# Encoder block on eight cores: last weight unit in three parts, square roots with scale and bias, left store on ScalarE's queue, new order of steps and transfers

### Which function is being tuned?

```python
# one layer, x (1, 512, 1024) for each of two groups, mem (1, 256, 1024)
u = rms_norm(x, norm_mix); proj = u @ w_in
q, k, v, z, xbc, dt_raw, gate_raw = split(proj)
y_attn = windowed_gqa(q, k, v, sink) @ w_br_attn
y_ssm = ssd_branch(xbc, z, dt_raw, ...) @ w_br_ssm     # conv of 5 taps, scans both ways, gated rms_norm
x = x + (gates[..., :1024] * y_attn + gates[..., 1024:] * y_ssm) @ w_out
x = x + cross_attention(x, mem, ...)                   # 4 heads
u = rms_norm(x, norm_ffn); gu = u @ w_gate_up
x = x + (silu(gu[..., :2816]) * gu[..., 2816:]) @ w_down
return rms_norm(x, norm_final)
```

### Which lines change?

The last unit's product runs in three parts, 512, 256 and 256 columns wide. The two right parts go to banks of their own (4 and 5), as the right half's older sum, in bank 3, is closed one unit earlier and added to the residual ahead. The sums of the parts' squares meet in the bias of the last square root. All other roots of the norms take scale 1/n and the bias EPS, which drops VectorE's small operation ahead of each. The store of the left half is issued by ScalarE. And the lists of all engines are in a new order, transfers included; the amount of work is otherwise the same. Shown are the functions that change and parts of the new order (the rest of the lists changes in the same manner).

```diff
+LAST_PARTS = (slice(0, BANK), slice(BANK, BANK + 256), slice(BANK + 256, D))
...
-    def store_result(n):
-        sp.wait_ge(sem["right_scaled" if n else "left_scaled"], 1)
-        c = slice(n * BANK, (n + 1) * BANK)
+    def store_right():
+        sp.wait_ge(sem["right_scaled"], 1)
+        c = slice(BANK, D)
         sp.dma_start(dram["y"][:, c], m.xn[:, c]).then_inc(sem["y_stored"], 16)
 
     tokens(0)
+    load_identity()
+    load_token_gain()
     tokens(1)
-    load_identity()
     first_half()
-    load_token_gain()
     tokens(2)
+    load_taps()
     tokens(3)
     unit("x", 0, 0)
     unit("x", 0, 1)
-    load_step_weights()
     unit("q", 0, 0)
-    load_taps()
+    load_rows()
     load_constants()
     unit("q", 1, 0)
-    load_rows()
+    load_step_weights()
     unit("q", 0, 1)
     unit("q", 1, 1)
-    load_reach()
     unit("bc", 0)
     unit("z", 0, 0)
...
-    def rows_of(u, kt, hi, lo, bank, first, last):
+    def rows_of(u, kt, hi, lo, bank, first, last, right_ends=False):
-                         w.parts(u, i * D + n * BANK, i * D + (n + 1) * BANK), first and i == 0, last and i == 1)
+                         w.parts(u, i * D + n * BANK, i * D + (n + 1) * BANK), first and i == 0, (last or right_ends and n == 1) and i == 1)
...
+    def last_down():
+
+        pe.wait_ge(sem["h_lo"], FFN_STEPS)
+        u, j = U["down", FFN_STEPS - 1], (FFN_STEPS - 1) % 2
+        w.wait(pe, u)
+        for bank, c in zip((2, 4, 5), LAST_PARTS):
+            a, b = c.start, c.stop
+            for i in range(2):
+                mm = product(pe, ps[:, bank, 0:b - a], (m.ht_hi[:, j, i], m.ht_lo[:, j, i]),
+                             w.parts(u, i * D + a, i * D + b), bank > 3 and i == 0, i == 1)
+            mm.then_inc(sem["w_used" if b == D else "half_done"], 1)
+
     def down(j):
         pe.wait_ge(sem["h_lo"], j + 1)
-        rows_of(U["down", j], 0, m.ht_hi[:, j % 2], m.ht_lo[:, j % 2], 2, j == 0, j == FFN_STEPS - 1)
+        rows_of(U["down", j], 0, m.ht_hi[:, j % 2], m.ht_lo[:, j % 2], 2, j == 0, False, j == FFN_STEPS - 2)
 
...
+    def root(to, squares, signal, n=D, offset=None):
+
+        act.activation(to, squares, ACT.Sqrt, scale=1.0 / n, bias=m.ss[:, 1, 15:16] if offset is None else offset).then_inc(sem[signal], 1)
+
     def token_root(s):
-        act.wait_ge(sem["x_mean"], s + 1)
-        copy(m.ss[:, 2, s:s + 1], m.ss[:, 1, s:s + 1], "x_root", func=ACT.Sqrt)
+        act.wait_ge(sem["x_sq"], s + 1)
+        root(m.ss[:, 2, s:s + 1], m.ss[:, 0, s:s + 1], "x_root")
 
     def high_tokens(half, kt):
 
...
-        act.activation(m.ss[:, 1, 14:15], m.ss[:, 0, 14:15], ACT.Sqrt)
+        act.activation(m.ss[:, 1, 14:15], m.ss[:, 1, 15:16], ACT.Sqrt)
...
-    def own_root(norm, a, b):
-        act.wait_ge(sem["n_mean"], norm + 1)
-        copy(m.ss[:, 2, 8 + a:8 + b], m.ss[:, 1, 8 + a:8 + b], "n_root", func=ACT.Sqrt)
-
     def memory_root():
-        own_root(0, 0, MB)
+        act.wait_ge(sem["mem_sq"], 1)
+        act.wait_ge(sem["w_hi_ready"], U["mem",] + 1)
+        root(m.ss[:, 2, 8:8 + MB], m.ss[:, 0, 8:8 + MB], "n_root")
 
     def branch_root():
-        act.wait_ge(sem["y_mean"], 1)
-        copy(m.ss[:, 2, 7:8], m.ss[:, 1, 7:8], "y_root", func=ACT.Sqrt)
+        act.wait_ge(sem["y_sum"], 1)
+        root(m.ss[:, 2, 7:8], m.ss[:, 1, 6:7], "y_root", 2 * D)
 
     def high_memory(t, n):
         high(("mem", t, n), m.mem_hi[:, 4 * n:4 * n + 4, t * P:(t + 1) * P])
         act.activation(m.sq_own, m.resid, ACT.Square, accum_out=m.ss[:, 0, 9 + norm:10 + norm]).then_inc(sem["n_sq"], 1)
...
 
     def last_squares(n):
         act.wait_ge(sem["added"], 5 + n)
-        c = slice(n * BANK, (n + 1) * BANK)
-        act.activation(m.sq_own[:, c], m.resid[:, c], ACT.Square, accum_out=m.ss[:, 0, 14 + n:15 + n]).then_inc(sem["n_sq"], 1)
+        c = LAST_PARTS[n]
+        to = m.ss[:, 1, 13:14] if n == 1 else m.ss[:, 0, 14 + n // 2:15 + n // 2]
+        act.activation(m.sq_own[:, c], m.resid[:, c], ACT.Square, accum_out=to).then_inc(sem["n_sq"], 1)
 
     def last_root():
-        own_root(3, 6, 7)
+
+        act.wait_ge(sem["n_sq"], 5)
+        act.wait_ge(sem["n_left"], 2)
+        root(m.ss[:, 2, 14:15], m.ss[:, 0, 15:16], "n_root", offset=m.ss[:, 1, 14:15])
 
     def last_scale():
 
         act.wait_ge(sem["n_rstd"], 4)
         act.wait_ge(sem["xg_ready"], 1)
         copy(m.xn[:, 0:BANK], m.xn[:, 0:BANK], "left_scaled", scale=m.ss[:, 0, 14:15])
+
+    def store_left():
+        act.wait_ge(sem["left_scaled"], 1)
+        act.dma_start(dram["y"][:, 0:BANK], m.xn[:, 0:BANK]).then_inc(sem["y_stored"], 16)
 
     load_roots()
...
-    unit("gu", 9, 1)
     unit("down", 7)
     unit("gu", 10, 0)
     hidden(8)
     unit("gu", 10, 1)
     silu_hidden(9)
     unit("down", 8)
+    hidden(9)
     unit("down", 9)
     silu_hidden(10)
-    hidden(9)
     unit("down", 10)
+    load_roots_again()
     hidden(10)
-    load_roots_again()
     last_squares(0)
     last_squares(1)
+    last_squares(2)
     last_root()
     last_scale()
+    store_left()
 
 
 def gpsimd_program(pool, m, sem, w):
...
     def add_ffn(n):
-        add_to_resid(("down", FFN_STEPS - 1), 4, 2, 3, n)
-
-    def resid_mean(norm):
-        mean_of(norm, norm + 1, norm + 2)
+        if n == 2:
+            dve.wait_ge(sem["w_used"], U["down", FFN_STEPS - 1] + 1)
+        else:
+            dve.wait_ge(sem["half_done"], 6 + n)
+        c = LAST_PARTS[n]
+        dve.tensor_tensor(m.resid[:, c], m.resid[:, c], ps[:, (2, 4, 5)[n], 0:c.stop - c.start], ALU.add).then_inc(sem["added"], 1)
+
+    def add_right_before():
+        dve.wait_ge(sem["w_used"], U["down", FFN_STEPS - 2] + 1)
+        c = slice(BANK, D)
+        chain(dve.tensor_tensor(m.resid[:, c], m.resid[:, c], ps[:, 3], ALU.add))
 
...
+    def left_mean():
+        dve.wait_ge(sem["n_sq"], 3)
+        dve.tensor_scalar(m.ss[:, 1, 12:13], m.ss[:, 0, 14:15], 1.0 / D, EPS, ALU.mult, ALU.add).then_inc(sem["n_left"], 1)
+
+    def middle_mean():
+        dve.wait_ge(sem["n_sq"], 4)
+        dve.wait_ge(sem["n_left"], 1)
+        dve.scalar_tensor_tensor(m.ss[:, 1, 14:15], m.ss[:, 1, 13:14], 1.0 / D, m.ss[:, 1, 12:13], ALU.mult, ALU.add).then_inc(sem["n_left"], 1)
+
     def last_norm():
         norm, c = 3, slice(14, 15)
-        dve.wait_ge(sem["n_sq"], 4)
-        chain(dve.tensor_tensor(m.ss[:, 0, c], m.ss[:, 0, c], m.ss[:, 0, 15:16], ALU.add))
-        dve.tensor_scalar(m.ss[:, 1, c], m.ss[:, 0, c], 1.0 / D, EPS, ALU.mult, ALU.add).then_inc(sem["n_mean"], 1)
         dve.wait_ge(sem["n_root"], norm + 1)
         dve.reciprocal(m.ss[:, 0, c], m.ss[:, 2, c]).then_inc(sem["n_rstd"], 1)
         dve.wait_ge(sem["n_rstd"], norm + 1)
-        dve.wait_ge(sem["xg_ready"], 2)
+        dve.wait_ge(sem["xg_ready"], 3)
         h = slice(BANK, D)
         dve.tensor_scalar(m.xn[:, h], m.xn[:, h], m.ss[:, 0, c], None, ALU.mult).then_inc(sem["right_scaled"], 1)
 
-    token_mean(0)
     scale_tokens(0)
-    token_mean(1)
     scale_tokens(1)
...
+    add_right_before()
     add_ffn(0)
+    add_ffn(1)
     last_gain(0)
-    add_ffn(1)
+    add_ffn(2)
+    left_mean()
+    middle_mean()
     last_gain(1)
+    last_gain(2)
     last_norm()
 
 
...
     turn_hidden(0)
     gate_up(2, 0)
     gate_up(2, 1)
+    turn_hidden(1)
     down(0)
     gate_up(3, 0)
-    turn_hidden(1)
+    gate_up(3, 1)
     turn_hidden(2)
-    gate_up(3, 1)
     down(1)
     gate_up(4, 0)
     gate_up(4, 1)
-    turn_hidden(3)
     down(2)
     gate_up(5, 0)
+    turn_hidden(3)
     gate_up(5, 1)
+    down(3)
     turn_hidden(4)
-    down(3)
     gate_up(6, 0)
     gate_up(6, 1)
     down(4)
+    gate_up(7, 0)
     turn_hidden(5)
-    gate_up(7, 0)
     gate_up(7, 1)
     down(5)
+    gate_up(8, 0)
     turn_hidden(6)
-    gate_up(8, 0)
-    turn_hidden(7)
...
```

More of the change, by code:

```diff
@@ L546, in sync_program @@
     unit("mem")
+    load_memory_gain()
     unit("mk", 0)
     unit("mk", 1)
+    unit("mk", 2)
     unit("mk", 3)
-    unit("mk", 2)
     unit("wa", 0)
+    unit("wa", 2)
+    unit("wa", 1)
+    load_gain("g_cross", 0)
+    unit("wa", 3)
+    unit("wo", 0)
     unit("mv", 0)
+    unit("wo", 1)
+    unit("wo", 2)
+    unit("mv", 1)
     load_resid()
[L554 to L558, removed]
     unit("wo", 3)
-    unit("mv", 1)
-    unit("wo", 2)
-    load_gain("g_cross", 0)
+    unit("wq", 0)
     unit("wq", 1)
     unit("wq", 2)
-    unit("wq", 0)
+    unit("mv", 2)
     unit("wq", 3)
-    unit("mv", 2)
     unit("mv", 3)
     unit("wc", 1)
+    unit("wc", 2)
+    unit("gu", 0, 0)
     unit("wc", 0)
-    unit("gu", 0, 0)
+    load_gain("g_ffn", 2)
     unit("gu", 0, 1)
-    load_gain("g_ffn", 2)
-    unit("wc", 2)
     unit("gu", 3, 1)
     unit("wc", 3)
-    unit("down", 1)
[L578 to L583, removed]
+    unit("gu", 2, 0)
+    unit("down", 0)
+    unit("gu", 1, 0)
+    unit("gu", 1, 1)
+    unit("down", 2)
+    unit("gu", 3, 0)
+    unit("gu", 2, 1)
+    unit("gu", 4, 0)
+    unit("down", 1)
+    unit("gu", 5, 1)
```

(285 more changed lines are left out.)

355 lines of the change are left out of this document (159 added, 196 removed).

### What did one profiled run look like?

One profiled execution on the slowest core, in us unless ns is written; L12 is line 12 of the kernel. 1 busy time (PEld: TensorE's weight loads), 2 busy tenths in 40 slices (PEclk: granted clock), 3 DMA queues, 4 the chain that ended last, 5 costly groups with the idle time before them and its releaser, 6 DMA issues.

```text
span 521.0 us, 6728 instructions; the slowest of 8 cores (514.3 to 521.0 us)
## 1 busy us (share of the span) xinstructions
PE 490.6 (94%) x2593; PEld 404.3 (78%) x2593; DVE 428.6 (82%) x477; ACT 349.6 (67%) x419; POOL 78.7 (15%) x78
## 2 busy tenths in 40 slices
PE   2899999899999999999999899999999989999995
PEld 2888887677777867888887688787889767888884
DVE  2689978698999969997998998697845878888985
ACT  3777877454676476656678868655776677777773
POOL 0113002353714135315400000000000000000000
PEclk9999999999999999999999999999999998999999
DMA  7955986609371961668599719489999999999911
GB/s 219 333 162 145 236 243 147 180 8 288 127 230 77 164 239 56 215 195 222 205 297 366 264 62 297 165 268 316 314 228 303 333 339 338 338 341 297 339 81 42
DMA packets 18672, 117.47 MB, mean 225 GB/s; under 512 B 2192, under 2 KB 2640, under 8 KB 5968
## 3 DMA queue, kind: packets, MB, share of 16 engines
q1 hardware_dynamic: 18640, 117.03, 71.3%
HBM read 116.47 MB, written 0.56 MB: 225 GB/s over the span
## 4 chain that ended last, share of the span: by engine, by line
PE 62%; DMA 17%; DVE 11%; ACT 5%; issue 2%; POOL 1%; SPq 1%; DVEq 0%; ACTq 0%
PE ps L378 18%; PE ps L382 17%; PE ps L381 17%; DMA work<-sums_dram 5%; DMA ring<-w_all_dram 5%; DVE ring L360 4%; DMA tokens<-w_all_dram 4%; DVE work L2076 2%; DMA late<-mem_dram 2%; ACT w_hi L354 1%; DMA work<-x_all_dram 1%; DVE work L2094 1%; PE ps L855 1%; PE ps L870 1%; PE ps L692 1%
## 5 line engine op out<-in xcount | busy, mean ns | idle before, releaser
L360 DVE TENSOR_TENSOR ring<-ring,w_hi 128x2048 fp32r<-128x2048 f32 x69 | 159.8, 2323 | 20.9 <-ACT w_hi L354 20.5
L354 ACT ACTIVATE w_hi<-ring 128x2048 fp32r<-128x2048 f32 x69 | 132.1, 1917 | 56.9 <-DMA ring<-w_all_dram 32.6
L378 PE MATMUL ps<-tokens,w_hi 128*128 128x512 f32 (+2 forms) x288 | 102.3, 355 | 4.1 <-DVE ring L360 2.2
L381 PE MATMUL ps<-tokens,w_hi 128*128 128x512 f32 (+2 forms) x288 | 98.6, 342 | 0.0
L382 PE MATMUL ps<-tokens,ring 128*128 128x512 f32 (+2 forms) x272 | 94.4, 347 | 0.0
L2076 DVE SCALAR_TENSOR_TENSOR work<-work,taps,work 128x512 f32<-128x512 f32 (+1 forms) x96 | 75.5, 787 | 5.2 <-POOL work L1863 1.0
L1235 ACT ACTIVATE work<-ps 128x512 f32<-128x512 f32 (+3 forms) x88 | 47.3, 552 | 45.0 <-PE ps L382 20.2
L378 PE MATMUL ps<-w_hi,work 128*128 128x512 f32 x164 | 66.2, 404 | 1.1 <-DVE work L1974 1.0
L378 PEld LDWEIGHTS ps<-tokens,w_hi 128*128 128x128 f32 x288 | 54.8, 190 | 14.1 <-issue 4.1
L382 PE MATMUL ps<-w_hi,work 128*128 128x512 f32 x164 | 65.0, 397 | 0.0
L381 PEld LDWEIGHTS ps<-tokens,w_hi 128*128 128x128 f32 x288 | 54.9, 190 | 7.1 <-issue 1.0
(11 more groups left out here) (210 smaller groups left out, 826.1 us busy)
## 6 DMA issues: line engine op xcount, KB each, us to landing
ring<-w_all_dram SPq DMA_DIRECT2D x69, 1024.0 KB, 8.5
late<-w_all_dram SPq DMA_DIRECT2D x14, 1024.0 KB, 10.8
tokens<-w_all_dram SPq DMA_DIRECT2D x11, 1024.0 KB, 12.3
work<-sums_dram SPq DMA_DIRECT2D x8, 512.0 KB, 11.2
work<-w_all_dram SPq DMA_DIRECT2D x4, 1024.0 KB, 16.5
work<-x_all_dram SPq DMA_DIRECT2D x4, 512.0 KB, 8.5
ring<-w_all_dram SPq DMA_DIRECT2D x2, 512.0 KB, 9.4
late<-g_ssm_dram SPq DMA_DIRECT2D x1, 1024.0 KB, 11.7
```

The lines of the kernel that those rows point to most:

```text
L354: act.activation(m.w_hi[:, u % NR_HI], m.raw[SLOT[u]], ACT.Copy).then_inc(sem["w_hi_ready"], 1)
L360: dve.tensor_tensor(m.w_lo[SLOT[u]], m.raw[SLOT[u]], m.w_hi[:, u % NR_HI].bitcast(F32), ALU.subtract).then_inc(sem["w_lo_dve"], 1)
L378: mm = pe.matmul(out, l_hi, r_hi, start=start, stop=False)
L381: pe.matmul(out, l_hi, r_lo, start=False, stop=False)
```

### How long did it take before?

| what | value |
|---|---|
| median of 3 runs | 522.68 us (522.66 to 524.4) |
| profiled execution, slowest core | 522.81 us, span 521.0 us |
| spans of the eight cores | 514.3 to 521.0 us |
| TensorE matmul busy | 490.6 us (94%) |
| VectorE, ScalarE, GpSimd busy | 428.6, 349.6, 78.7 us |
| HBM read | 116.47 MB, 225 GB/s over the span |

### What was expected?

The prediction took TensorE to bound the kernel, its matmuls busy for 490.6 of 521.0 us. Taking off tail, start and scattered idle time gave 522.7 - 0.6 - 0.3 - 1.4 = 520.4 us, range 516.5 to 523.6.

### Did it help?

Faster: a run takes 1.0% less time than it did.

The kernel after took 520.05 us (median of 5 runs; 518.69 to 520.05 us in three of them) against 522.72 us before: a ratio of 0.9896, interval 0.9852 to 0.994. The same kernel, run again (12 runs, beside 23 of the kernel before), gave 0.9943 (0.9918 to 0.9969), or 3.0 us. With more runs on both sides that is the better measure of the gain. The time is that of the slowest core, and the cores moved closer together: in the nine and 23 of these runs that the ratio uses, the span of the slowest core fell from 520.3 to 517.1 us in the mean, the mean of all eight from 516.0 to 514.6 us, and that of the fastest core rose from 511.0 to 512.5 us.

The account below looks back on a forecast made before the run.

Parts of the forecast that it names:

- scattered idle time: TensorE's idle time between first transposes and last matmul, some 14 us; one to two us net expected back, 1.4 us reckoned.
- The feed-forward hole: Feed-forward part, TensorE busy 8.31 of 10 us, then clock 0.83; filling it returns up to 1.7 us, about as much of clock.
- Tail, 0.6 us: Behind the last matmul: 0.2 us from the arithmetic and 0.4 us from issuing the last store earlier, together 0.6 us.
- the arithmetic: Tail: add shrinks from 0.68 to about 0.35 us, two one-element operations leave, VectorE's queue takes part back; 0.2 us gained.
- VectorE's left gain: Tail: the left half's gain of 0.69 us stands ahead of the last add in VectorE's queue, taking back part of the saving.
- the two small operations and the two half-size gains: Tail: two operations of 0.15 us and two half-size gains stand ahead of the reciprocal in VectorE's queue, taking back saving.
- Two stores on two queues: Tail: stores no longer queue on one engine, where two took 0.82 us; the last is issued 0.4 us earlier.
- Start, 0.3 us: Kernel start: each missing small VectorE operation saves about 0.2 us, 0.3 us in all.
- The way to the slower side: New order opens a hole ahead of a late unit, clock falls: 3.4 us lost, 0.9 gained, 525.2 us; slower has chance 0.13.

### Why was the prediction right, and which step of it was mis-sized?

The prediction said 520.4 us, range 516.5 to 523.6; 520.05 us was measured, and a ratio of 0.9943 (0.9918 to 0.9969) when the changed kernel ran again, 3.0 us. The sign and the size held, the size in part by luck: 1.4 of the 2.3 us forecast stood for scattered idle time, with the feed-forward part as the case to be filled, and that part gave little.

- **Main cause.** The gain comes from the order of the transfers in the state-space part, about 60 to 240 us. There the kernel before left TensorE idle for 2.1 us in the mean of the cores and 4.3 us on the slowest one, because weight units and state sums landed later than the engines came to them: on the slowest core ScalarE waited 24.4 us for units and GpSimd 14.6 us for sums. After, no core idles there. With the new order only up to the attention scores, plus the changed functions, the kernel had the whole gain (ratio 0.9941, 0.9921 to 0.9961). With nothing changed but the transfers of this stretch, TensorE's idle time from 60 to 240 us fell to 0.15 us on every core, and its way through the state-space part, with the same list of steps, fell from 210.9 to 208.7 us in the mean of the cores and from 214.5 to 209.9 us on the slowest. The whole time of that kernel is known from two runs only (520.2 and 521.4 us).
- **Scattered idle time, 14 us, of which 1.4 us were to return net.** The size was near: in the two profiled executions 2.1 us came back in the middle and 1.4 us between 420 and 480 us, and 1.6 us were lost again between 270 and 300 us, as memory tokens now wait without filler. That is 1.9 us net of the mean core. Some 0.8 of the 1.4 us may be the spread between executions, as the old order there also gave 0.6 us in another one.
- **The feed-forward hole, taken as the case to be filled.** This is the step whose weight was wrong. The hole (8.31 of 10 us busy, clock 0.83 behind it) was to return up to 1.7 us and about as much of clock. It was filled, but gave little: with one late transfer moved ahead it vanished, and the time stayed within what the runs can tell (0.999, 0.9965 to 1.0016), as on one core the next late unit opened another hole, of 2.6 us. The whole new order behind the attention scores, which fills it too, gave nothing that the times show (0.9943 with it, 0.9941 without). The state-space part, which decided, was not looked at.
- **What the slow cores cost.** The forecast reckoned with one core. The middle's idle time was 0.5 to 4.3 us by core and the time is that of the slowest, so the change took 3.2 us off the span of the slowest core and 1.4 us off the mean of the eight (means of the runs behind the ratio 0.9943).
- **Tail, 0.6 us.** Measured: 6.18 to 5.44 us behind the last matmul, so 0.74. The split was wrong: 0.2 us were expected from the arithmetic, but from the last matmul's end to the reciprocal it fell from 2.14 to 1.60 us. VectorE's left gain did delay the last add, as expected (it starts 0.27 instead of 0.06 us behind the last matmul). But the two small operations and the two half-size gains, which were to stand ahead of the reciprocal, ran beside ScalarE's last square and root, and the last square, 0.2 us shorter, was not in the sum. With the changed functions alone, in the old order, the kernel had this shorter tail and a ratio of 1.0005 (0.9973 to 1.0037): three quarters of a microsecond can't be told from the spread of the runs.
- **Two stores on two queues.** The second was to be issued 0.4 us earlier, and it was: it starts 0.95 us behind the start of the reciprocal, before 1.3 us. By the Trainium skill ("DMA: Bandwidth & Descriptors", Issuing engines are not separate DMA queues) a second issuing engine saves only the time to issue. The trace agrees: one issue took 0.34 to 0.43 us. Half of it was lost again, as the later of the two transfers landed 2.5 us after its issue began, before 2.3 us at most, so of the tail's 0.74 us only 0.74 - 0.54 = 0.2 us is left for the stores.
- **Start, 0.3 us.** Idle time before 30 us was 12.0 us before and 11.7 after in the mean, but between 10.3 and 14.2 us on single cores; nothing can be read from it.
- **The way to the slower side.** A fresh hole did open from 270 to 300 us, but it cost 1.6 us of idle time and not 3.4 with the clock. The clock of that stretch was 0.89 on two cores and 0.94 and 0.95 on two more; before, it was 0.94 on four.

What stays open: which of the moved transfers of the middle matters. The transfer of the branch gain (1 MB) left its place ahead of the state sums, for which GpSimd then waited less, and the second halves of `z` units 0, 2 and 3 came forward; these were not tried apart, and so it is not shown how much of the holes came from late units and how much from late sums.

### What carries over to other kernels?

A list of transfers and the lists of steps are one schedule. New steps with the old transfers cost 26 us here, where the whole gain was 3, and new transfers under the old steps broke the start, by one small load that the old steps asked for before it was sent early enough; without the start's transfers they fitted. So after any reordering, read each engine's wait for a landing before the total. And compare the idle time of all cores by stage: in one stage it differed from 0.5 to 4.3 us between cores of one run, and the time is that of the slowest. Read it from more than one execution too: the idle time near 427 us was 1.4 us in the mean in one and 0.6 us in another with the same order.

### What did the runs show that was not expected?

- The order of transfers alone can hold back a kernel whose DMA engines are only 0.58 busy in the stretch: 171 GB/s before and 173 after on core 4 from 60 to 215 us, and yet 4.3 us of idle TensorE in the one and none in the other.
- With the old transfers under the new steps, the granted clock was 0.50 in the mean of the whole 10 us stretch in which a hole of 9.25 us ended, so every matmul in it ran at the lower level.
- On the one core whose clock fell in the state-space part, the clock cost about as much as the idle time: with the middle's transfers reordered, core 6 went through the same list of matmuls in 208.0 instead of 214.5 us, with some 3.2 us less idle time.
- Cores of one run differ by more than the change: spans of 514.3 to 521.0 us before, with the same program on each. The change narrows this: in the mean of the runs behind the ratio 0.9943, slowest and fastest core were 9.3 us apart before and 4.6 us after.
